# Four edits to a streaming encoder layer: value weighting on ScalarE, decay sums moved, third chunk on VectorE, state update in two array halves

## The diff under test

ScalarE writes the values of heads 1 to 3 already multiplied by their column weight, where VectorE multiplied them afterwards. The decay sums go from the end of the piece `cols` to a piece of their own, half a product earlier. The third chunk is scaled by VectorE, and GpSimd begins its other two pieces when that chunk is split. The second half tile is loaded in four pieces, not two. The update contracts over rows 0 to 63 and 64 to 127 in turn, the second padded with zeros from row 80 on; the read does its 64 prompt and 16 sample frames in turn, without the copy of the queries with zeroed columns (QD).

```diff
-PIECES = [4 if n == 0 else 2 if n == 1 or n >= NT - 2 else 1 for n in range(NT)]
+PIECES = [4 if n < 2 else 2 if n >= NT - 2 else 1 for n in range(NT)]
...
-PRE[slot("o", 0)] += [("exps", 0)]
+PRE[slot("o", 0)] += [("decay_sums", 0), ("exps", 0)]
...
-    KV, KVO, vwso = sb("KV", [CL, PC + 1, DH + DE]), sb("KVO", [OWN, DH + DE]), sb("vwso", [OWN, DE])
+    KV, KVO, vwso = sb("KV", [CL, PC + 1, DH + DE]), sb("KVO", [P, DH + DE]), sb("vwso", [P, DE])
...
             chunk(1, 0)
-            load_piece(1, 0)
             chunk(0, 1)
-            load_piece(1, 1)
+            load(1)
             chunk(1, 1)
...
             g.wait_ge(sem("prm_in"), 16)
-            for c in (2, PC + 1, PC):
+            g.wait_ge(sem("xl"), chunk_parts(2))
+            for c in (PC + 1, PC):
                 frames_gain(c)
...
             frames_hi(1, 0)
-            hi(1, 0)
             frames_hi(0, 1)
-            hi(1, 1)
+            for x in range(3):
+                hi(1, x)
             frames_hi(1, 1)
+            hi(1, 3)
             frames_hi(2)
...
+                    def keys_values(rs_, c_):
+                        if j == 0:
+                            return act.activation(KV[rs_, c_, 0:WN], bank[rs_, :], ACT.Copy)
+                        act.activation(ktok[rs_, c_, :], bank[rs_, 0:DH], ACT.Copy)
+                        return act.activation(vws[rs_, c_, 0:DH], bank[rs_, DH:WN], ACT.Identity, scale=colv[rs_, c_, j:j + 1])
...
-                        g_read(act.activation(KV[:, c, 0:WN], bank[0:CL, :], ACT.Copy), use)
+                        g_read(keys_values(slice(0, CL), c), use)
...
-                    dve.tensor_copy(Q[:, 2 * h:2 * h + 2, :, :], o)
-                    dve.wait_ge(sem("g_set"), 2)
-
-                    t_read(dve.tensor_copy(QD[:, 2 * h:2 * h + 2, :, LP:OWN], o[:, :, :, LP:OWN]), use)
+                    t_read(dve.tensor_copy(Q[:, 2 * h:2 * h + 2, :, :], o), use)
...
-                        dve.tensor_copy(vws[:, :, DH:DE], coln[:, :, h:h + 1])
-                        tt(vws[:, :, 0:DH], vws[:, :, 0:DH], colv[:, :, h:h + 1].to_broadcast([CL, PC + 1, DH]), ALU.mult
-                           ).then_inc(sem("vws1"), 1)
+                        if h:
+                            dve.tensor_copy(vws[:, :, DH:DE], coln[:, :, h:h + 1]).then_inc(sem("vws1"), 1)
+                        else:
+                            dve.tensor_copy(vws[:, :, DH:DE], coln[:, :, 0:1])
+                            tt(vws[:, :, 0:DH], vws[:, :, 0:DH], colv[:, :, 0:1].to_broadcast([CL, PC + 1, DH]), ALU.mult
+                               ).then_inc(sem("vws1"), 1)
...
             frames_gain(0, 1)
-            lo(1, 0, 0)
             frames_lo(0, 1)
+            lo(1, 0, 1)
             frames_gain(1, 1)
-            lo(1, 1, 1)
+            lo(1, 2, 2)
             frames_lo(1, 1)
+            lo(1, 3, 3)
+            frames_gain(2, 1)
             frames_lo(2)
...
-                    V.link(tt(KV[0:REM, PC, 0:WN], KV[0:REM, PC, 0:WN], QT[0:REM, :], ALU.add))
+                    if j:
+                        V.inc(tt(ktok[0:REM, PC, :], ktok[0:REM, PC, :], QT[0:REM, 0:DH], ALU.add))
+                        V.link(stt(vws[0:REM, PC, 0:DH], QT[0:REM, DH:WN], colv[0:REM, PC, j:j + 1], vws[0:REM, PC, 0:DH],
+                                   ALU.mult, ALU.add))
+                    else:
+                        V.link(tt(KV[0:REM, PC, 0:WN], KV[0:REM, PC, 0:WN], QT[0:REM, :], ALU.add))
...
                         ins.then_inc(sem("t_cols"), 1)
+                    if part == "decay_sums":
+                        pe.wait_ge(sem("own_rows"), 1)
                         for h_ in range(HEADS):
...
-                        mm(B6[0:OWN, 0:DE], QD[:, h, 0, :], CTD[:, h, 0, :], True, False)
                         for x in range(2):
-                            mm(B6[0:LP, 0:DE], Q[:, h, x, 0:LP], CTP[:, h, x, :], False, False)
-                        mm(B6[0:OWN, 0:DE], QD[:, h, 1, :], CTD[:, h, 1, :], False, True).then_inc(sem("t_st"), 1)
+                            for fs, ct in ((slice(LP, OWN), CTD), (slice(0, LP), CTP)):
+                                ins = mm(B6[fs, 0:DE], Q[:, h, x, fs], ct[:, h, x, :], x == 0, x == 1)
+                        ins.then_inc(sem("t_st"), 1)
...
-                        for rs_, bank in ((slice(0, LP), PB45), (slice(LP, OWN), PB67)):
-                            for x in range(2):
-                                ins = mm(bank[:, x, 0:DE], kown[rs_, x * P:(x + 1) * P], vwso[rs_, :])
+                        for x in range(2):
+                            for rs_, bank in ((slice(0, LP), PB45), (SIDE, PB67)):
+                                ins = mm(bank[:, x, 0:DE], KVO[rs_, x * P:(x + 1) * P], vwso[rs_, :])
```

More of the change, by code:

```diff
@@ L270, in build @@
     G_, WST, WSO, EMN = range(4)
-    Q, QD = sb("Q", [P, HEADS, 2, OWN]), sb("QD", [P, HEADS, 2, OWN])
+    Q, QD = sb("Q", [P, HEADS, 2, OWN]), sb("QD", [P, P + WN // 2])
     (SO, at_so), (GM, at_gm), (GC, at_gc) = (sb_at(n_, [OWN, D]) for n_ in ("SO", "GM", "GC"))
@@ L291, in build @@
     assert (HEADS - 1) * OWN + 2 <= 2 * DE
-    KV, KVO, vwso = sb("KV", [CL, PC + 1, DH + DE]), sb("KVO", [OWN, DH + DE]), sb("vwso", [OWN, DE])
-    ktok, vws, kown, vown = KV[:, :, 0:DH], KV[:, :, DH:DH + DE], KVO[:, 0:DH], KVO[:, DH:DH + DE]
+    KV, KVO, vwso = sb("KV", [CL, PC + 1, DH + DE]), sb("KVO", [P, DH + DE]), sb("vwso", [P, DE])
+    ktok, vws, kown, vown = KV[:, :, 0:DH], KV[:, :, DH:DH + DE], KVO[0:OWN, 0:DH], KVO[0:OWN, DH:DH + DE]
     kT = sb("kT", [P, 2, OWN])
@@ L513, in frames_gain @@
             def frames_gain(c):
[L515 to L518, removed]
+                g.wait_ge(sem(("xo_in", "xr_in")[c - PC]), 16)
+                o, raw = ((XOR[:, :, :], raw_o), (XRR[:, :, R_LO], raw_r))[c - PC]
+                m = (OX, REM)[c - PC]
                 g.tensor_tensor(o, raw, bc_k(vec("g_pre_mix"), KT, m), ALU.mult).then_inc(sem("xg_rest"), 1)
             g.memset(mhalf[:, :], -0.5).then_inc(sem("g_set"), 1)
-            g.memset(QD[:, :, :, :], 0.0).then_inc(sem("g_set"), 1)
+            g.memset(QD[:, :], 0.0).then_inc(sem("g_set"), 1)
             g.wait_ge(sem("g_set"), 1)
             g.wait_ge(sem("prm_in"), 16)
-            for c in (2, PC + 1, PC):
+            g.wait_ge(sem("xl"), chunk_parts(2))
+            for c in (PC + 1, PC):
                 frames_gain(c)
@@ L557, in gained @@
                 n = chunk_parts(c, x)
-                act.wait_ge(sem("xg" if n < 5 else "xg_rest"), n if n < 5 else n - 4)
+                act.wait_ge(sem("xg" if n < 6 else "xg_rest"), n if n < 6 else n - 5)
             def frames_hi(c, x=1):
@@ L661, in parts @@
                         ext, rem = OWN + PC * CL, OWN + PC * CL + EXT
-                        act.wait_ge(sem("zeros"), 3)
+                        act.wait_ge(sem("zeros"), 5)
                         f(row(6)[:, OWN:ext], row(6)[:, OWN:ext], "w_exp", ACT.Exp, bias=m0[:, 2:3])
@@ L698, in _ @@
                     wait(act, "t_ct", j)
+                    def keys_values(rs_, c_):
[3 more added lines that the diff above has]
+                        return act.activation(vws[rs_, c_, 0:DH], bank[rs_, DH:WN], ACT.Identity, scale=colv[rs_, c_, j:j + 1])
+                    if c == 0 and j == 1:
+                        act.wait_ge(sem("cols"), 3)
                     if c < PC:
-                        g_read(act.activation(KV[:, c, 0:WN], bank[0:CL, :], ACT.Copy), use)
+                        g_read(keys_values(slice(0, CL), c), use)
                     elif c == S_REM:
                         if j == 0:
-                            act.wait_ge(sem("zeros"), 3)
-                        act.activation(KV[0:REM, PC, 0:WN], bank[0:REM, :], ACT.Copy)
+                            act.wait_ge(sem("zeros"), 5)
+                        keys_values(slice(0, REM), PC)
                         g_read(act.activation(QT[0:REM, :], bank[REM:2 * REM, :], ACT.Copy), use)
@@ L711, in _ @@
                             act.wait_ge(sem("rs"), 1)
-                        f(KV[SIDE, PC, 0:WN], bank[SIDE, :], "side")
-                        g_read(act.activation(KVO[:, 0:WN], bank[0:OWN, :], ACT.Identity, scale=rs80), use)
+                        keys_values(SIDE, PC).then_inc(sem("side"), 1)
+                        g_read(act.activation(KVO[0:OWN, 0:WN], bank[0:OWN, :], ACT.Identity, scale=rs80), use)
                 elif kind == "cab":
@@ L760, in frames_gain @@
                 ks = part_of(c, x)
-                tt(XPR[:, c, ks], raw_p[:, c, ks], bc_k(vec("g_pre_mix", ks.start, 4), 4, CL), ALU.mult).then_inc(sem("xg"), 1)
+                n = ks.stop - ks.start
+                tt(XPR[:, c, ks], raw_p[:, c, ks], bc_k(vec("g_pre_mix", ks.start, n), n, CL), ALU.mult).then_inc(sem("xg"), 1)
             def frames_lo(c, x=1):
@@ L909, in parts @@
                         dve.wait_ge(sem("cols"), 3)
-                        dve.wait_ge(sem("zeros"), 3)
```

(15 more changed lines are left out.)

## The computation

```python
def mlstm_chunk(carry, blk):
    C0, n0, m0 = carry
    q, k, v, it, lf = blk
    b = jnp.cumsum(lf, axis=-1)
    a = b + m0[..., None]
    dmat = jnp.where(causal, b[..., :, None] - b[..., None, :] + it[..., None, :], -jnp.inf)
    m = jnp.maximum(a, jnp.max(dmat, axis=-1))
    w_state, w_intra = jnp.exp(a - m), jnp.exp(dmat - m[..., None])
    p = w_intra * jnp.einsum('bhtd,bhsd->bhts', q, k)
    num = jnp.einsum('bhts,bhse->bhte', p, v) + w_state[..., None] * jnp.einsum('bhed,bhtd->bhte', C0, q)
    ...
    w_last, ws = w_state[..., -1], w_intra[..., -1, :]
    C1 = w_last[..., None, None] * C0 + jnp.einsum('bhs,bhse,bhsd->bhed', ws, v, k)
    n1 = w_last[..., None] * n0 + jnp.einsum('bhs,bhsd->bhd', ws, k)
```

## Where the time went without the edit

| What | Before |
|---|---|
| Median of the runs | 386.99 us |
| Profiled execution, its time and its span | 386.1 us, 384.5 us |
| TensorE matmuls busy | 367.1 us (95%) |
| VectorE busy | 294.0 us (76%) |
| ScalarE busy | 243.8 us (63%) |
| GpSimd busy | 15.3 us (4%) |
| Granted TensorE clock, mean of each core | 0.986 to 0.996 |

### Its profile

How to read it: one execution, slowest core, us unless ns; L and a number is a source line. 1 busy time by engine, 2 the same in 40 slices (tenths; PEclk the granted TensorE clock), 3 DMA queues, 4 the chain that set the end, 5 groups by cost and what they waited for, 6 DMA issues and landing times.

```text
span 384.5 us, 5369 instructions; the slowest of 8 cores (381.2 to 384.5 us)
## 1 busy us (share of the span) xinstructions
PE 367.1 (95%) x1686; PEld 256.8 (67%) x1686; DVE 294.0 (76%) x317; ACT 243.8 (63%) x346; POOL 15.3 (4%) x20
## 2 busy tenths in 40 slices
PE   8989999999999999999999899997999999999893
PEld 6657876766667778767777576664666666666562
DVE  2798769983947993399629984899978999887782
ACT  2666577788508565868266359966656877765750
POOL 0050010000000000000000000000011000000000
PEclk9999999978999999999999999999999999999999
DMA  6999588996970059003996179999987999999961
GB/s 94 353 307 327 206 257 259 295 335 209 286 219 3 0 143 318 33 1 98 44 88 290 20 209 300 326 319 339 320 295 210 326 344 338 349 343 340 318 219 34
DMA packets 18322, 87.64 MB, mean 228 GB/s; under 512 B 4968, under 2 KB 5480, under 8 KB 8952
## 3 DMA queue, kind: packets, MB, share of 16 engines
q1 hardware_dynamic: 18296, 87.31, 77.1%
HBM read 84.62 MB, written 2.68 MB: 227 GB/s over the span
## 4 chain that ended last, share of the span: by engine, by line
PE 67%; DVE 12%; issue 7%; DMA 6%; ACT 3%; SPq 2%; DVEq 0%; POOL 0%; POOLq 0%; ACTq 0%
PE g L1094 55%; PE pair L1094 11%; DVE LO L755 7%; DMA RAW<-wts 3%; DMA WK<-xo 3%; PE t L1098 1%; SPq L444 1%; ACT WK L645 1%; ACT HI L548 1%; SPq L440 1%; DVE CV L989 1%; PE t L1094 1%; ACT L548 0%; DVE WK L1063 0%; DVE WK L822 0%
## 5 line engine op out<-in xcount | busy, mean ns | idle before, releaser
L755 DVE TENSOR_TENSOR LO<-RAW,HI 128x2048 fp32r<-128x2048 f32 (+2 forms) x82 | 172.7, 2128 | 15.9 <-ACT HI L548 14.4
L548 ACT ACTIVATE HI<-RAW 128x2048 fp32r<-128x2048 f32 (+2 forms) x82 | 145.6, 1788 | 32.7 <-DMA RAW<-wts 20.0
L1094 PE MATMUL g<-HI,XOH 128*80 128x512 f32 (+2 forms) x128 | 52.7, 411 | 0.0
L1094 PE MATMUL g<-HI,XOL 128*80 128x512 f32 (+2 forms) x128 | 51.3, 401 | 0.0
L1094 PE MATMUL g<-LO,XOH 128*80 128x512 f32 (+2 forms) x128 | 51.0, 399 | 0.0
L1094 PE MATMUL g<-HI,XPH 128*128 128x512 f32 x96 | 39.6, 412 | 2.6 <-DVE XPL L769 1.0
L1094 PE MATMUL g<-LO,XPH 128*128 128x512 f32 x96 | 37.9, 395 | 0.0
L1094 PE MATMUL g<-HI,XPL 128*128 128x512 f32 x96 | 37.9, 394 | 0.0
L645 ACT ACTIVATE WK<-U,cst_sb 128x64 f32<-128x64 f32 x124 | 31.1, 405 | 3.0 <-DVE CV L989 3.0
L1094 PEld LDWEIGHTS g<-LO,XOH 128*80 128x80 f32 (+2 forms) x128 | 21.5, 168 | 9.0
L1094 PEld LDWEIGHTS g<-HI,XOH 128*80 128x80 f32 (+2 forms) x128 | 21.5, 168 | 8.1
(11 more groups left out here) (229 smaller groups left out, 520.0 us busy)
## 6 DMA issues: line engine op xcount, KB each, us to landing
RAW<-wts SPq DMA_DIRECT2D x72, 1024.0 KB, 9.2
RAW<-wts SPq DMA_DIRECT2D x6, 512.0 KB, 12.7
CTD<-ctd SPq DMA_DIRECT2D x1, 1028.0 KB, 25.9
ctp_o<-CTP SPq DMA_DIRECT2D x4, 257.0 KB
ctd_o<-CTD SPq DMA_DIRECT2D x4, 257.0 KB
WK<-xp SPq DMA_DIRECT2D x4, 256.0 KB, 9.1
RAW<-wts SPq DMA_DIRECT2D x4, 256.0 KB, 8.0
WK<-xo SPq DMA_DIRECT2D x1, 632.0 KB, 11.6
```

Of the source, the lines that this page charges most:

```text
L548: act.activation(o, i, fn, **kw).then_inc(sem(name), 1)
L755: tt(LO[:, s, c], RAW[:, s, c], HI[:, n % HR, c].bitcast(F32), ALU.subtract).then_inc(sem("w_lo"), 1)
L1094: return pe.matmul(o, w, x, start=start, stop=stop)
```

## Expected

The prediction took TensorE to bound the kernel, busy 367.1 of 384.5 us. Start 2.3, heads 3.1 and decay sums 0.3 summed to 5.7 us less, so 381.3 us, range 378.0 to 385.3 us.

## Measured

Change in run time: -0.59%.

The changed kernel takes 0.9941 times the kernel before, with a 95% interval of 0.9917 to 0.9966: 387.09 us, the median of all 18 runs of the kernel before, become about 384.8 us, 2.3 us less. In part of the runs one die or both ran at a lower clock, on either kernel; the ratios leave those runs out, which left 8 of the changed kernel (384.19 to 386.02 us) and one each of the last two experiments, whose ratios are therefore rough.

The account below looks back on a forecast made before the run.

Parts of the forecast that it names:

- the heads: Update and read matmuls paired on two array halves, three heads counted: 2.4 + 0.7 = 3.1 us saved.
- the start's lead: Before the feed-forward tiles: TensorE's third chunk, at 26.43 us, starts 2.3 us earlier.
- The update overlaps: Update's four matmuls, 2.12 us: pairs could save up to 1.06 us a head; 0.75 of it taken, 2.4 us.
- The update's gain reaches the end: Whatever TensorE need not do or wait for before the feed-forward tiles shortens the run, unless weight transfers take it back.
- The read in two column halves gains a little: Read's five matmuls, 2.47 us: up to 0.99 us a head; trusted less, 0.25 of it taken, 0.7 us for three heads.
- The start gains 2.3 us: Third chunk's scaling and VectorE subtracts at the start: 1.7 + 1.8 - 1.2 = 2.3 us.
- as the sum had it: In the start's 1.7 + 1.8 - 1.2 = 2.3 us, VectorE's added product of 1024 columns costs about 1.2 us.
- The lower clock near 85 us may stay, and 0.3 us is gained there: Clock of 0.69 in 85 to 92 us cost 2.2 us, may stay; decay sums fill a short wait, 0.3 us.
- The weighting on VectorE is off the path: Weighting of values leaves VectorE, but its tiles are ready in time: gain nothing.

Follow-up runs that it names:

- the last two experiments: The changed kernel with the start of before (388.05 us, 0.9985 of before); the changed kernel with all values weighted on VectorE (387.55 us, 0.9972 of before).

## Looking back

### Why the prediction was too large by more than half

It forecast 5.7 us less, and 2.3 us (0.59%, 0.34 to 0.83%) were measured. The main cause is in the heads, which were to save 3.1 us. The update in two row halves saves TensorE 1.05 us a head, 4.2 us in all, but with the old update put back alone the changed kernel is only 1.1 us slower. The read in two column halves, forecast as a small gain, costs 1.4 us: with the old read put back alone the kernel takes 0.9904 of before instead of 0.9941. Together the two come out at about 0.3 us lost. These sizes are differences of noisy ratios. In the traces, one execution of each kernel, cores at the same clock agree within about 0.2 us, and they show the same. From head 0's update to head 3's every core took 162.6 us before; after, three cores take 161.1 us, and the five on which the granted clock fell in between take 162.7 us and gain nothing.

What is gained lies mostly ahead of that stretch. The slowest cores of the two profiles are 1.9 us apart, and from the gates to head 0's update the one takes 64.7 us and the other took 66.3, since a stretch at the lower clock near 85 us is gone. 384.8 us lies in the forecast range of 378.0 to 385.3 us, at its upper end, and that is in part luck, as misses of both signs meet in it: the start's lead is 0.2 us instead of 2.3, the read a loss instead of a gain, the clock 1.6 us instead of 0.3.

- **The update overlaps: right, and under-sized on TensorE.** The four matmuls of an update took 2.12 us and now take 1.07, in every head. The forecast counted three quarters of that, for three heads.
- **The update's gain reaches the end: wrong.** The failed step is that whatever TensorE no longer does before the feed-forward tiles shortens the run. Heads 0 and 1 do pass their gain on (28.5 us became 27.4 from head 0's update to head 1's state, 22.9 became 21.9 from head 1's to head 2's). At head 2 VectorE stands right behind: TensorE's wait before the convolution's transposes grew from 1.3 to 2.3 us, which is all of head 2's gain. After waits of 2.3 to 2.4 us there the clock fell on 19 of 32 cores (four kernels with the update in halves), with 1.3 us on none of 24 (three kernels without). The next product then took 7.12 instead of 5.57 us. No run changed that wait alone, so that the lower clock comes of it is likely and not shown. With the update alone on the kernel before, TensorE also waited 1.2 us for the transposed keys of head 2, and the kernel took 0.9993 of before: no gain beyond the noise.
- **The read in two column halves gains a little: wrong in sign.** Its pairs do not overlap, and a read takes 2.82 us against 2.47. The timeline of head 0's read after (start us, us, engine, line, operation; PEld is the weight load):

```profile
106.52 0.61 PE L1111 MATMUL pair<-CTD,Q 128*16 128x257 f32 x2
107.05 0.65 PE L1111 MATMUL pair<-CTP,Q 128*64 128x257 f32 x2
107.63 0.61 PE L1111 MATMUL pair<-CTD,Q 128*16 128x257 f32 x2
108.17 0.65 PE L1111 MATMUL pair<-CTP,Q 128*64 128x257 f32 x2
108.74 0.66 PE L1111 MATMUL pair<-KVO,pT 80*80 80x257 f32 x2
```

```profile
106.51 0.11 PEld L1111 LDWEIGHTS pair<-CTD,Q 128*16 128x16 f32 x2 [0.40 <-issue]
107.05 0.19 PEld L1111 LDWEIGHTS pair<-CTP,Q 128*64 128x64 f32 x2 [0.43 <-issue]
107.63 0.11 PEld L1111 LDWEIGHTS pair<-CTD,Q 128*16 128x16 f32 x2 [0.39 <-issue]
108.17 0.19 PEld L1111 LDWEIGHTS pair<-CTP,Q 128*64 128x64 f32 x2 [0.43 <-issue]
108.74 0.22 PEld L1111 LDWEIGHTS pair<-KVO,pT 80*80 80x80 f32 x2 [0.39 <-issue]
```

Each matmul starts 0.53 to 0.58 us after the one before, and each load waits for about 0.4 us. Two loads of the read before wait in the same way:

```profile
108.80 0.63 PEld L1094 LDWEIGHTS pair<-CTP,Q 128*64 128x64 f32 x4 [0.37 <-issue]
109.82 0.22 PEld L1094 LDWEIGHTS pair<-CTD,QD 128*80 128x80 f32 x2 [0.39 <-issue]
```

They are the two at which the number of columns changes, from 80 to 64 and back; its other loads do not wait. In the new read the number changes at every load, from 80 to 16, three times between 16 and 64, and back to 80, and all five wait. In the update both parts are 64 rows, and there four matmuls fit in 1.07 us. The Trainium skill, TensorEngine Tiling (Array Packing), Key Properties, says that different tiles can load and multiply in parallel, and that changing the tiling mode, not just the tile, drains TensorE. The traces agree with it, the update in its 1.07 us and the read in its waits of about 0.4 us at each change. A read with two equal column halves was not run, so whether that would overlap stays open.

- **The start gains 2.3 us: wrong in size and in what follows.** The forecast took the time saved in VectorE's subtracts for time saved on TensorE. The subtract of the third chunk beside GpSimd did shrink from 3.11 to 1.23 us, and VectorE got the product of 1.22 us, as the sum had it. But before the change TensorE had waited only 0.9 us for the third chunk, and 0.8 us for an earlier subtract; now it waits 0.6 us for a piece of the second half tile instead, and the third chunk starts 1.0 us earlier, not 2.3. Then the new kernel moves GpSimd's other pieces on, so that another subtract takes 1.93 instead of 0.41 us, and VectorE falls behind. TensorE's lead of 1.0 us is 0.2 us at the gates, median of eight cores. The Trainium skill, SBUF — State Buffer, Terms, says that VectorE and GpSimd share a pair of ports as an exclusive lock that is held for the whole instruction. The trace agrees: the 1.93 us subtract ends at 28.73 us, just after GpSimd's piece at 28.44.
- **The lower clock near 85 us may stay, and 0.3 us is gained there: too small.** It is gone on all eight cores after; seven of eight had it before. Against the one core at the full clock it cost 1.5 us on four cores and 3.0 us on the three slowest, from the gates to head 0's state. TensorE then waited less for the keys, so by head 0's update 0.7 and 2.2 us of that were left (64.8 and 66.3 us from the gates on, against 64.1). The changed kernel takes 64.7 us there, so the three slowest cores gain 1.6 us. Four kernels with the old start, of which one had the decay sums moved alone, show the lower clock on 24 of 32 cores; three with the new start and the moved sums show it on none of 24. The move alone took the time of before (1.0004); the changed kernel with the old start put back took 0.9985 of before, in one run.
- **The weighting on VectorE is off the path: wrong once the update is shorter.** That was read from the kernel before, where it held. With all values weighted on VectorE again, TensorE waits 1.2 instead of 0.3 us for head 2's keys, head 2's state to head 3's takes about 1 us longer, and the one comparable run was 1.2 us slower.

Taken one at a time from the changed kernel, the update is worth 1.1, the start 1.7 and the weighting 1.2 us, and the read costs 1.4: 2.6 us, near the 2.3 measured. The middle two rest on one run each, the other two on ratios whose intervals overlap, and the parts lean on each other, so the sum shows their order of size and no more.

### What to carry to other kernels

Time taken off the busiest engine counts only up to the next engine's own chain: find, for each saving, the wait behind it that ends last, and how long it would then be. Price a removed operation in the schedule that the other edits make, not in the one before. A long operation of GpSimd that is moved meets other operations of VectorE; follow it to where it lands.

### What was not expected of the hardware

Padding the second part of the update from 16 to 64 rows, and taking the halves in turn, halved four fp32 matmuls (2.12 to 1.07 us), while 64 and 16 columns in turn were slower than overlapping columns (2.82 against 2.47 us). Padding and order were changed together, so which of them the update needed was not shown. And a wait that grew by only 1.0 us, from 1.3 to 2.3, was followed by a lower clock in five of eight cores, which cost another 1.5 us on each of them (42.4 instead of 40.9 us from head 2's state to head 3's): a saving can turn into a loss of the same size.
